# Operands ahead of z rows, and the silu of z behind the last exponential

## The chip, the core and the metric

The kernel runs on one core of a Trainium2 chip. The metric is the device time of one launch in microseconds; the median of three runs of the kernel before is 2038.41.

## The reference, cut to what matters

The model is a two-layer trunk (mixers and a squared-relu MLP over a context and a latent sequence) followed by a second block on 256 tokens of width 1024: a gated delta rule, a SwiGLU, a dilated attention and another SwiGLU. The change lies in the gated delta rule:

```python
def _gated_deltanet(h, w_in, conv_w, a_log, dt_bias, norm_w, w_out):
    proj = h @ w_in                                   # 1024 -> q, k, v (conv + silu), z, a, b
    qkv = silu(causal_depthwise_conv(proj[..., :3072], conv_w))
    z = proj[..., 3072:4096]
    ...
    o = _chunk_gated_delta_rule(q, k, v, g, beta)     # 8 heads, 128 x 128
    o = o * rsqrt(mean(o * o) + eps)
    o = o * norm_w * silu(z)
    return o @ w_out
```

Inside the rule, for each chunk: `gc = cumsum(g)`, `decay = exp(gc_i - gc_j)` under a causal mask, a unit lower triangular matrix `a = I + strict(k k^T * beta * decay)`, its inverse applied to `v * beta` and `k * beta * exp(gc)`, the masked product `q k^T * decay`, and the state passed from chunk to chunk. All of it is in float32.

## The kernel before

Everything is laid out by hand: each engine has a program of its own, written as Python generators that issue instructions and yield, and the order on an engine is the order in which its generators are advanced. Engines meet only through semaphores. Weights of 1 MB come by SyncE's queue into three slots (RAW); ScalarE writes the rounded high part (WHI), VectorE the rest (WLO), each in two halves, and TensorE makes three products per tile of weights.

In the delta rule's stage the kernel works on chunks of 128 tokens, two of them, and on 8 heads in two sets of four: four groups (`GROUPS`), each with 128 x 512 tiles. Two streams are woven one step against one step: `pe_rest`, `act_rest`, `dve_rest`, `pool_rest` on one side (convolved projections, then the z projection, then the operands), and `pe_inverses` and its companions on the other, which build the inverse by doubling blocks. The last two levels and a half of the inverse run beside z and operands. A level has three steps of four blocks, one for each group: a product c (16 matmuls with 64 columns, tiles AR and XN, emptied by ScalarE into R), a product d (R and AR, emptied by VectorE into AR) and a turn t (transposes of AR with CF, emptied by ScalarE into AR).

The operands (`pe_operands`) have two steps for each group. The first, `osum`, is four matmuls that spread the running sums of g over a bank; VectorE subtracts into PMD (L96), ScalarE takes the exponential of PMD (for the second chunk one more exponential, straight from the bank). The second, `op`, takes three banks at once, turns keys and values and multiplies keys by queries; ScalarE copies the keys with a scale into X (X2 and X3 are two tiles shown as X), VectorE scales the values into X and multiplies the products by the exponential into XR.

PSUM has eight banks. In this stage the z rows use the ring `gring` of banks 0 to 3, one for each of the four blocks of z (two column halves, two row tiles). Inverse and operands share the ring of banks 5, 6 and 7: whoever takes a bank waits (`wait_free`) until the work three takes earlier has been emptied. A z row is 12 matmuls with 512 columns; eight rows make z, two for each block, the second of which completes it. Where a row begins a new tile of weights, the two split halves of the next tile are issued on ScalarE and VectorE. When a block of z is complete, ScalarE takes its silu into AR and GpSimd multiplies it by the norm's weight (`z` in `pool_rest`), which the output of the rule needs much later (`pool_outgate`).

ScalarE's silu and its exponential live in different function tables, so ScalarE loads a table wherever one follows the other.

Behind this stage `pe_chunks` sets the ring to banks 5, 6, 7, 2, 3, 4 and runs the value products, states and outputs; ScalarE's first instruction there copies the first value product.

Of the kernel before, what the change touches and what calls it, by code (L numbers as in the profile page):

```python
# [113 lines left out]
class Ring:  # L114
# [8 lines left out]
    def next(self):  # L123
        self.n += 1
        return self.banks[(self.n - 1) % len(self.banks)]
# [56 lines left out]
def program(nc, T, out):  # L182
    ctx = ExitStack()
    with ctx:
# [126 lines left out]
        def wait_free(key):  # L311

            had = banks.before.get(key)
            if had is None or pe.eng is None:
                return
            for s in signals:
                if ("free", had) in s.at:
                    pe.wait_ge(s, ("free", had))
                    return
            raise KeyError(had)  # L320
# [93 lines left out]
        def row_steps(ws, tls, apart):  # L414


            steps = [((c, w), ti) for c, w in enumerate(ws) for ti in tls]
            return sorted(steps, key=lambda s: s[1] if s[0][0] >= len(ws) - apart else -1)

        def pe_rows(key, ws, tls, lhs, need, r=gring, apart=0):  # L420
            n, nk = ws[0][5], sum(w[3] for w in ws)
            for (c, w), ti in row_steps(ws, tls, apart):
                t = use(*w)
                hi, lo = t.of(t.hi), t.of(t.lo)
                if c == 0:
                    banks.take((key, ti), r)
                    wait_free((key, ti))
                o = banks.of((key, ti))[:, 0:n]
                for k in range(t.nk):
                    kk = t.k0 - ws[0][2] + k  # L430
                    pe.wait_ge(dve_w, ("lo", t.i, 2 * k // t.nk))
                    need(kk, ti)
                    lh, ll = lhs(kk, ti)
                    m = pe.matmul3(o, lh, ll, hi[:, k, :], lo[:, k, :], kk == 0, kk == nk - 1)
                said = [("used", t.i)] if ti == tls[-1] else []
                if c == len(ws) - 1:
                    said.append(("acc", key, ti))
                if said:
                    m.then_inc(pe_gemm, *said)
                yield  # L440
# [7 lines left out]
        def act_rows(key, ws, tls, evac=None, apart=0, late=False):  # L448
            for (c, w), ti in row_steps(ws, tls, apart):
                split_with(act_splits, ws, tls, c, ti, late)  # L450
                if c == len(ws) - 1 and evac:
                    evac(ti)
                yield

        def dve_rows(key, ws, tls, evac=None, apart=0, late=False):
            for (c, w), ti in row_steps(ws, tls, apart):
                split_with(dve_splits, ws, tls, c, ti, late)
                if c == len(ws) - 1 and evac:
                    evac(ti)
                yield  # L460

        def pool_rows(key, ws, tls, evac=None):
            for c, w in enumerate(ws):
                for ti in tls:
                    if c == len(ws) - 1 and evac:
                        evac(ti)
                    yield
# [195 lines left out]
        def normed(t):  # L663
            def need(k, ti):
                pe.wait_ge(dve_tn, ("lo", t, ti, k // 4))
            return need

        def rows_of(t):
            def lhs(k, ti):
                hi, lo, cs = block(t, ti)  # L670
                return hi[:, k, cs], lo[:, k, cs]
            return lhs
# [1414 lines left out]
        TLS = (2, 3)  # L2087
# [606 lines left out]
        def z_spec(c):  # L2694
            return spec("gdn_w_in_2", 0, 0, 8, 3072 + 512 * c, 512)
# [5 lines left out]
        def pe_rest():  # L2701
            qn, ops = pe_l2(0), pe_operands()
            for n, c in enumerate(CONVS):
                for f, _ in enumerate(pe_conv(c)):
                    if n >= ALONE:
                        if n > ALONE:
                            next(qn, None)
                        yield
                if n == 0:
                    pe_ab()  # L2710
                elif n == 1:
                    pe_abturn()
                elif n == 4:
                    pe_sums()
                if n < ALONE:
                    yield
            run(qn)
            for c in range(2):
                for i, _ in enumerate(pe_rows(("z", c), z_spec(c), TLS, rows_of("gdn"), normed("gdn"))):
                    if 4 * c + i >= 2:  # L2720
                        next(ops)
                    yield
            yield from ops

        def act_z(c):
            def evac(ti):
                act.wait_ge(pe_gemm, ("acc", ("z", c), ti))
                act.act(ZS[:, ti - 2, 512 * c:512 * c + 512], banks.of((("z", c), ti)), ACT.Silu).then_inc(
                    act_gd, ("free", (("z", c), ti)), ("z", c, ti))
            return evac  # L2730

        def act_rest():
            qn, ops = act_l2(0), act_operands()
            for n in range(12):
                act_splits(conv_tile(n))
                if n == 5:
                    act_sums()
                if n >= 1:
                    act_conv(CONVS[n - 1])
                if n > ALONE:  # L2740
                    next(qn, None)
                if n >= ALONE:
                    yield
                if n >= 2:
                    act_convsilu(CONVS[n - 2])
                if n == 2:
                    act_gates_of_rule()
                if n > ALONE:
                    next(qn, None)
                yield  # L2750
            run(qn)
            for c in range(2):
                for i, _ in enumerate(act_rows(("z", c), z_spec(c), TLS, act_z(c))):
                    if (c, i) == (0, 0):
                        act_conv(CONVS[11])
                        act_convsilu(CONVS[10])
                    if (c, i) == (0, 1):
                        act_convsilu(CONVS[11])
                    if 4 * c + i >= 2:
                        next(ops)  # L2760
                    yield
            yield from ops

        def dve_rest():
            for r in RAWSb:
                dve.memset(r[:, 0:3], 0.0).then_inc(dve_gd, "pads")
            qn, ops = dve_l2(0, 128.0), dve_operands()
            for n in range(12):
                dve_splits(conv_tile(n))
                if n == 1:  # L2770
                    dve_ab()
                elif n == 2:
                    dve_abturn()
                elif n == 5:
                    dve_sums()
                elif n == 6:
                    dve_ratesums()
                if n > ALONE:
                    next(qn, None)
                if n >= ALONE:  # L2780
                    yield
                if n >= 1:
                    dve_conv(CONVS[n - 1])
                if n == 3:
                    dve_gates_of_rule()
                if n > ALONE:
                    next(qn, None)
                yield
            run(qn)
            for c in range(2):  # L2790
                for i, _ in enumerate(dve_rows(("z", c), z_spec(c), TLS)):
                    if (c, i) == (0, 0):
                        dve_conv(CONVS[11])
                    if 4 * c + i >= 2:
                        next(ops)
                    yield
            yield from ops

        def pool_rest():
            qn = pool_l2(0)  # L2800
            for n in range(12):
                if n > ALONE:
                    next(qn, None)
                if n >= ALONE:
                    yield
                if n > ALONE:
                    next(qn, None)
                yield
            run(qn)

            def z(c):
                def evac(ti):
                    z4 = h4(ZS[:, ti - 2, 512 * c:512 * c + 512])
                    pool.wait_ge(act_gd, ("z", c, ti))
                    pool.tt(z4, z4, mid(GNW, 4), ALU.mult).then_inc(pool_gd, ("z", c, ti))
                return evac
            for c in range(2):
                for _ in pool_rows(("z", c), z_spec(c), TLS, z(c)):
                    yield
            yield  # L2820
            yield


        S1, VN = NB, TB
# [846 lines left out]
```

## Time and profile before

| what | value |
|---|---|
| runs | 2035.04, 2038.41, 2038.45 us; median 2038.41 |
| span of the profiled execution | 2034.6 us; the page gives no time of it beside the span, and the fastest run is 0.4 above it |
| busy | TensorE 1862.9 us (92%), VectorE 1230.9 (60%), ScalarE 927.5 (46%), GpSimd 380.1 (19%) |
| chain that ended last | PE 74%; DVE 9%; ACT 7%; DMA 5%; issue 3%; POOL 2% |
| mean granted clock of TensorE | 0.952 of full |

The chain is the work that ended last, followed back from the end of the span; an engine's share in it says how much of the span would move with that engine. The granted clock is 1.00 at 2.4 GHz and 0.50 at 1.2 GHz. The stage in question lies between about 1235 and 1455 us of the span, the z rows between about 1364 and 1422.

### The profile page before, as it was taken

The numbers are of one execution on the slowest core, as the hardware profiler recorded it, in microseconds if no ns is written. First come the engines' busy times: TensorE is split into PE (matmuls) and PEld (weight loads), VectorE is DVE, ScalarE is ACT, GpSimd is POOL, SyncE is SP. The second block draws the span as 40 slices with busy tenths as digits, with TensorE's granted clock in tenths as the row PEclk, the third lists the DMA queues.
The fourth block names the chain that finished last, engine by engine and source line by source line (L and its number), as shares of the span: only waits on it lengthen the run. The fifth ranks groups of instructions, "written<-read, shape, count | busy, mean of one in ns | idle before, by whom it ended". The sixth has DMA issues, their size and how long they took to land.

```text
span 2034.6 us, 26541 instructions
## 1 busy us (share of the span) xinstructions
PE 1862.9 (92%) x10825; PEld 1533.9 (75%) x10825; DVE 1230.9 (60%) x1701; ACT 927.5 (46%) x1433; POOL 380.1 (19%) x428
## 2 busy tenths in 40 slices
PE   5879977999999999886989998899899999989999
PEld 2766655777788778674768888898778877777887
DVE  2554557666677556557366666764477746557774
ACT  3543434344455444453344446445444435454442
POOL 2120122221132112112021112212211104311110
PEclk9898987899999999998789998999999999999999
DMA  8452554355556566442255654321155554414554
GB/s 286 128 205 99 205 153 145 124 176 178 185 169 207 190 229 222 155 139 62 64 193 186 193 177 142 91 84 62 63 174 192 177 196 166 166 53 147 193 188 135
DMA packets 218245, 320.44 MB, mean 157 GB/s; under 512 B 8582, under 2 KB 123978, under 8 KB 217740
## 3 DMA queue, kind: packets, MB, share of 16 engines
q1 hardware_dynamic: 212916, 308.97, 46.6%
q0 software_dynamic: 1744, 6.03, 0.9%
q10 hardware_dynamic: 3464, 3.75, 0.6%
q8 instruction: 86, 1.41, 0.3%
q14 instruction: 35, 0.29, 0.0%
HBM read 317.68 MB, written 1.05 MB: 157 GB/s over the span
## 4 chain that ended last, share of the span: by engine, by line
PE 74%; DVE 9%; ACT 7%; DMA 5%; issue 3%; POOL 2%; SPq 0%; ACTq 0%; DVEq 0%; POOLq 0%
PE ps L69 72%; PE ps L77 3%; DVE WLO L86 3%; DMA RAW<-in_w_up_dram 2%; ACT WHI L80 1%; DMA RAW<-in_w_in_dram 1%; DMA RAW<-in_w_mod_dram 1%; DVE AR L86 1%; ACT AR L80 1%; ACT PMD L80 1%; DVE TT L86 1%; POOL SM L86 1%; DVE PMD L86 1%; ACT L80 1%; ACT TT L80 1%
## 5 line engine op out<-in xcount | busy, mean ns | idle before, releaser
L86 DVE TENSOR_TENSOR WLO<-RAW,WHI 128x1024 fp32r<-128x1024 f32 (+2 forms) x498 | 604.1, 1254 | 323.2 <-ACT WHI L80 322.9
L80 ACT ACTIVATE WHI<-RAW 128x1024 fp32r<-128x1024 f32 (+2 forms) x498 | 482.0, 1017 | 408.8 <-PE ps L69 312.7
L69 PE MATMUL ps<-TT,WHI 128*128 128x512 f32 (+1 forms) x1808 | 580.7, 381 | 12.2 <-DVE TT L86 7.0
L69 PE MATMUL ps<-TT,WLO 128*128 128x256 f32 x1632 | 430.7, 282 | 0.0
L69 PE MATMUL ps<-WHI,TT 128*128 128x512 f32 (+2 forms) x1200 | 372.9, 384 | 27.1 <-DVE WLO L86 23.3
L69 PEld LDWEIGHTS ps<-TT,WHI 128*128 128x128 f32 x1808 | 323.6, 192 | 72.3 <-issue 12.2
L69 PE MATMUL ps<-WHI,ARR 128*128 128x512 f32 x1120 | 354.9, 393 | 7.4 <-DVE ARR L86 4.3
L69 PEld LDWEIGHTS ps<-TT,WLO 128*128 128x128 f32 x1632 | 313.2, 192 | 14.7
L69 PEld LDWEIGHTS ps<-WHI,TT 128*128 128x128 f32 x1200 | 225.4, 194 | 78.7 <-DVE WLO L86 29.3
L69 PEld LDWEIGHTS ps<-WHI,ARR 128*128 128x128 f32 x1120 | 210.2, 188 | 58.9 <-issue 9.2
L69 PE MATMUL ps<-WLO,TT 128*128 128x512 f32 (+2 forms) x600 | 225.2, 375 | 0.0
L69 PE MATMUL ps<-WLO,ARR 128*128 128x512 f32 x560 | 218.2, 390 | 0.0
L86 POOL TENSOR_TENSOR AR<-AR 128x512 f32<-128x512 f32 x70 | 85.2, 1217 | 528.3 <-ACT ARR L80 298.8
L80 ACT ACTIVATE AR<-ps 128x256 f32<-128x256 f32 (+3 forms) x183 | 81.5, 466 | 145.1 <-PE ps L69 77.4
L99 DVE TENSOR_REDUCE AR<-ps 128x256 f32<-128x512 f32 x184 | 125.7, 685 | 34.0 <-PE ps L69 33.2
L69 PEld LDWEIGHTS ps<-WLO,TT 128*128 128x128 f32 x600 | 116.7, 194 | 16.6
L86 POOL TENSOR_TENSOR XR<-XR,AR 128x512 f32<-128x512 f32 (+1 forms) x50 | 72.0, 1443 | 271.3 <-DVE AR L86 251.7
L69 PEld LDWEIGHTS ps<-WLO,ARR 128*128 128x128 f32 x560 | 105.2, 188 | 20.9
L86 POOL TENSOR_TENSOR SM<-SM 128x1 f32<-128x1 f32 (+4 forms) x87 | 75.0, 863 | 121.9 <-DVE SM L93 54.2
L77 PE MATMUL ps<-CF,AR 128*128 128x128 f32 (+2 forms) x392 | 64.1, 289 | 33.3 <-DVE AR L86 12.4
L80 ACT ACTIVATE AR<-AR 128x512 f32<-128x512 f32 (+3 forms) x88 | 53.0, 605 | 89.5 <-DVE AR L99 85.0
L77 PEld LDWEIGHTS ps<-CF,AR 128*128 128x128 f32 (+2 forms) x392 | 47.9, 149 | 45.2 <-issue 24.7
(198 smaller groups left out, 1870.8 us busy)
## 6 DMA issues: line engine op xcount, KB each, us to landing
RAW<-in_w_mod_dram SPq DMA_DIRECT2D x48, 1024.0 KB, 5.6
RAW<-in_w_up_dram SPq DMA_DIRECT2D x48, 1024.0 KB, 5.5
RAW<-in_w_down_dram SPq DMA_DIRECT2D x48, 1024.0 KB, 5.2
RAW<-in_ffn_w_in_dram SPq DMA_DIRECT2D x44, 1024.0 KB, 5.1
RAW<-in_w_in_dram SPq DMA_DIRECT2D x20, 1024.0 KB, 5.5
RAW<-in_ffn_w_out_dram SPq DMA_DIRECT2D x20, 1024.0 KB, 5.1
RAW<-in_dil_w_in_dram SPq DMA_DIRECT2D x18, 1024.0 KB, 4.9
RAW<-in_gdn_w_in_dram SPq DMA_DIRECT2D x16, 1024.0 KB, 5.6
```

What stands on the lines that cost most here:

```text
L69: return Made(None if self.eng is None else self.eng.matmul(o, l, r, start=start, stop=stop))
L77: return Made(None if self.eng is None else self.eng.transpose(o, i, idn))
L80: return Made(None if self.eng is None else self.eng.activation(o, i, f, **k))
L86: return Made(None if self.eng is None else self.eng.tensor_tensor(o, a, b, op))
L99: return Made(None if self.eng is None else self.eng.tensor_reduce(o, i, AX.X, op, **k))
```

## The change

On TensorE, ScalarE and VectorE each step that held a z row and then an operand step now issues the operand step first and the z row second. The first two z rows have no operand step beside them. ScalarE no longer takes the silu of a block when the block is complete; the four silus are issued behind the last operand step, in steps of their own. GpSimd's four multiplications follow them, in steps 11 to 14 of its stream.

```diff
@@ pe_rest
             for c in range(2):
-                for i, _ in enumerate(pe_rows(("z", c), z_spec(c), TLS, rows_of("gdn"), normed("gdn"))):
+                rows = pe_rows(("z", c), z_spec(c), TLS, rows_of("gdn"), normed("gdn"))
+                for i in range(4):
                     if 4 * c + i >= 2:
                         next(ops)
+                    next(rows)
                     yield
             yield from ops
@@ act_rest
             for c in range(2):
-                for i, _ in enumerate(act_rows(("z", c), z_spec(c), TLS, act_z(c))):
+                rows = act_rows(("z", c), z_spec(c), TLS)
+                for i in range(4):
+                    if 4 * c + i >= 2:
+                        next(ops)
+                    next(rows)
                     if (c, i) == (0, 0):
                         act_conv(CONVS[11])
                         act_convsilu(CONVS[10])
                     if (c, i) == (0, 1):
                         act_convsilu(CONVS[11])
-                    if 4 * c + i >= 2:
-                        next(ops)
                     yield
             yield from ops
+            for c in range(2):
+                for ti in TLS:
+                    act_z(c)(ti)
+                    yield
@@ dve_rest
             for c in range(2):
-                for i, _ in enumerate(dve_rows(("z", c), z_spec(c), TLS)):
+                rows = dve_rows(("z", c), z_spec(c), TLS)
+                for i in range(4):
+                    if 4 * c + i >= 2:
+                        next(ops)
+                    next(rows)
                     if (c, i) == (0, 0):
                         dve_conv(CONVS[11])
-                    if 4 * c + i >= 2:
-                        next(ops)
                     yield
             yield from ops
@@ pool_rest
+            for _ in range(10):
+                yield
             for c in range(2):
-                for _ in pool_rows(("z", c), z_spec(c), TLS, z(c)):
+                for ti in TLS:
+                    z(c)(ti)
                     yield
-            yield
-            yield
```

TensorE at the first `op` step, before: the product c of a level (AR, XN), the z row (WHI, WLO with TT), then the turns and products of the operands (CF, AR and AR).

```order
L69 MATMUL ps<-AR,XN 128x64 x16
L69 MATMUL ps<-WHI,TT 128x512
L69 MATMUL ps<-WLO,TT 128x512
L69 MATMUL ps<-WHI,TT 128x512 x2
L69 MATMUL ps<-WLO,TT 128x512
L69 MATMUL ps<-WHI,TT 128x512 x2
L69 MATMUL ps<-WLO,TT 128x512
L69 MATMUL ps<-WHI,TT 128x512 x2
L69 MATMUL ps<-WLO,TT 128x512
L69 MATMUL ps<-WHI,TT 128x512
L77 MATMUL ps<-CF,AR 128x128 x2
L69 MATMUL ps<-AR 128x128
```

The same place on TensorE now.

```order
L69 MATMUL ps<-AR,XN 128x64 x16
L77 MATMUL ps<-CF,AR 128x128 x2
L69 MATMUL ps<-AR 128x128
L77 MATMUL ps<-CF,AR 128x128 x2
L69 MATMUL ps<-AR 128x128
L77 MATMUL ps<-CF,AR 128x128 x2
L69 MATMUL ps<-AR 128x128
L77 MATMUL ps<-CF,AR 128x128 x2
L69 MATMUL ps<-AR 128x128
L69 MATMUL ps<-WHI,TT 128x512
```

The operand step has moved ahead of the z row, so it now follows the inverse's product directly, and the inverse's next product (R, AR) follows the z row.

ScalarE at the third sum, before: the copies of a product c (R), the split of the next weights (WHI), silu of a z block (AR from ps, 512 columns), the two exponentials (PMD), silu of the next z block, the keys' copy (X).

```order
L80 ACTIVATE R<-ps 128x256 x4
L80 ACTIVATE WHI<-RAW 128x1024 x2
L80 ACT_TABLE_LOAD
L80 ACTIVATE AR<-ps 128x512
L80 ACT_TABLE_LOAD
L80 ACTIVATE PMD<-ps 128x512
L80 ACTIVATE PMD<-PMD 128x512
L80 ACT_TABLE_LOAD
L80 ACTIVATE AR<-ps 128x512
L80 ACTIVATE X_51<-ps,AR 128x128 x4
```

ScalarE now, from the same copies to the end of the stage (R from ps with 512 columns is an exponential; of the eight at the end the first four are the silus of z, the rest the first copies of the value products).

```order
L80 ACTIVATE R<-ps 128x256 x4
L80 ACTIVATE PMD<-ps 128x512
L80 ACTIVATE PMD<-PMD 128x512
L80 ACTIVATE WHI<-RAW 128x1024 x2
L80 ACTIVATE X_51<-ps,AR 128x128 x4
L80 ACTIVATE AR<-ps 128x8x32 x4
L80 ACTIVATE R<-ps 128x512
L80 ACTIVATE PMD<-PMD 128x512
L80 ACTIVATE R<-ps 128x256 x4
L80 ACTIVATE X_51<-ps,AR 128x128 x4
L80 ACT_TABLE_LOAD
L80 ACTIVATE AR<-ps 128x512 x8
```

The exponentials stand ahead of the split, the table loads between are gone, and one load with the four silus stands behind the last copy of keys.

VectorE at the third sum, as a piece of the difference: the exponents' input (PMD), the rest of the weight split (WLO) and the subtractions that empty a product d (AR from AR and ps).

```order
 L86 TENSOR_TENSOR XN<-AR,CF 128x512 x2
-L86 TENSOR_TENSOR WLO<-RAW,WHI 128x1024 x2
 L96 SCALAR_TENSOR_TENSOR PMD<-ps,AR,CF 128x128 x4
+L86 TENSOR_TENSOR WLO<-RAW,WHI 128x1024 x2
 L86 TENSOR_TENSOR AR<-AR,ps 128x8x32 x4
```

The weight split has moved from ahead of the exponents' input to right ahead of the subtractions.

## Rows read from the trace of the kernel before

**Rows 1.** TensorE's waits, 1376 to 1436: waited for, us in total, times, longest.

```profile
PE ps L69 <- ACT X L80: 3.7, 3, 1.2
PE ps L77 <- ACT X L80: 1.2, 1, 1.2
```

**Rows 2.** TensorE's timeline, 1378 to 1427: start, us, instruction, count, idle before.

```profile
1378.97 3.68 PE L69 MATMUL ps<-AR,XN 128*128 128x64 f32 x32
...
1382.46 0.48 PE L69 MATMUL ps<-WHI,TT 128*128 128x512 f32 x1
...
1385.30 0.38 PE L77 MATMUL ps<-CF,AR 128*128 128x128 f32 x2
1385.52 0.39 PE L69 MATMUL ps<-AR 128*128 128x128 f32 x2
...
1388.46 3.79 PE L69 MATMUL ps<-R,AR 128*128 128x64 f32 x32 [1.23 <-ACT X L80]
1392.06 0.48 PE L69 MATMUL ps<-WHI,TT 128*128 128x512 f32 x1
...
1395.80 1.04 PE L77 MATMUL ps<-CF,AR 128*128 128x128 f32 x8
...
1398.53 0.47 PE L69 MATMUL ps<-WHI,TT 128*128 128x512 f32 x1
...
1404.55 5.87 PE L69 MATMUL ps<-AR,XN 128*128 128x64 f32 x32 [1.23 <-ACT X L80]
1410.17 0.77 PE L69 MATMUL ps<-WHI,TT 128*128 128x512 f32 x1
...
1414.18 1.05 PE L69 MATMUL ps<-CF,AR 128*128 128x128 f32 x8
1415.07 4.01 PE L69 MATMUL ps<-R,AR 128*128 128x64 f32 x32
1418.89 0.48 PE L69 MATMUL ps<-WHI,TT 128*128 128x512 f32 x1
...
1424.91 1.97 PE L77 MATMUL ps<-CF,AR 128*128 128x128 f32 x16 [1.23 <-ACT X L80]
1426.72 1.06 PE L69 MATMUL ps<-CF,AR 128*128 128x128 f32 x8
```

**Rows 3.** Busy by stretch: length, then PE, PEld, DVE, ACT, POOL, granted clock, DMA.

```profile
1386.00:1388.00 2.00, 1.23 (x12) 1.04 (x10) 0.73 (x3) 0.83 (x4) 1.27 (x1) 1.00 0.00 0
...
1405.90:1412.60 6.70, 6.70 (x28) 6.22 (x28) 1.96 (x3) 3.09 (x6) 2.56 (x2) 0.50 0.01 2
```

**Rows 4.** ScalarE's timeline, 1382 to 1441.

```profile
1382.69 0.38 ACT L80 ACTIVATE R<-ps 128x256 f32<-128x256 f32 x1 [0.51 <-PE ps L69]
1383.09 1.28 ACT L80 ACT_TABLE_LOAD   x1
...
1388.28 2.02 ACT L80 ACTIVATE WHI<-RAW 128x1024 fp32r<-128x1024 f32 x2
...
1416.43 0.60 ACT L80 ACTIVATE PMD<-ps 128x512 f32<-128x512 f32 x1 [0.15 <-DVE PMD L96]
1416.93 0.62 ACT L80 ACTIVATE PMD<-PMD 128x512 f32<-128x512 f32 x1
...
1440.14 0.60 ACT L80 ACTIVATE AR<-ps 128x512 f32<-128x512 f32 x1 [4.82 <-PE ps L69]
```

**Rows 5.** VectorE's timeline, 1411 to 1417.

```profile
1411.82 2.36 DVE L86 TENSOR_TENSOR WLO<-RAW,WHI 128x1024 fp32r<-128x1024 f32 x2 [2.38 <-ACT WHI L80]
1415.27 1.13 DVE L96 SCALAR_TENSOR_TENSOR PMD<-ps,AR,CF 128x128 f32<-128x128 f32 x4 [1.09 <-PE ps L69]
1416.32 0.41 DVE L86 TENSOR_TENSOR AR<-AR,ps 128x256 f32<-128x256 f32 x1
```

**Rows 6.** GpSimd's timeline, 1415 to 1447.

```profile
1415.06 1.27 POOL L86 TENSOR_TENSOR AR<-AR,SM 128x512 f32<-128x512 f32 x1 [3.27 <-ACT AR L80]
...
1446.91 0.20 POOL L93 TENSOR_SCALAR SM<-SM 128x4 f32<-128x4 f32 x1 [23.02 <-DVE SM L99]
```

## The prediction, made before the changed kernel was run

> **What bounds the kernel now.** Read the page first: TensorE is busy 92% of the span and has 74% of the chain that ended last, so an edit counts only where TensorE stands still or runs slowly. The diff touches one stage, and the next view is TensorE's list of waits there, [rows 1]: four waits of 1.2 us for ScalarE's instructions that write X, which are the scaled copies of the turned keys (ACT, `act_operands`, L80). The timeline of TensorE, [rows 2], puts them in the program. I call the last levels of the inverse C4, D4, T4, C5, D5, T5, C6, D6 (four blocks each, one per group), the operand steps S0 to S3 (sums) and O0 to O3 (turns and key-query products), and the z rows Z1 to Z8. The order before is Z3 S0 C4, Z4 O0 D4, Z5 S1 T4, Z6 O1 C5, Z7 S2 D5, Z8 O2 T5, S3 C6, O3 D6. The cause is PSUM: inverse and operands rotate through three banks (5, 6, 7), O takes all three at once, and the inverse step right behind it has to wait until ScalarE has copied the keys out. The reader should see that a z row, which has banks of its own (0 to 3), stands ahead of the pair and not between.
>
> The third view is the granted clock, [rows 3]: full (1.00) across the first such wait, half (0.50, the 1.2 GHz level) from 1405.9 to 1412.6, just behind the second.
>
> **What goes.** All from [rows 2], at the times of the profiled execution. The pairs of O start 0.22 us apart (1385.30, 1385.52) while a pair lasts 0.38, so a wait shown as 1.23 behind O costs 1.23 + 0.16 = 1.39 us of start time. It stands behind O0 (to 1388.46), O1 (to 1404.55) and O2 (to 1424.91): 3 x 1.39 = 4.17. T4 lasts 1398.53 - 1395.80 = 2.73, T5 without a sum ahead of it 1426.72 - 1424.91 = 1.81: T4 loses 0.92, because S1 has just taken a bank that VectorE must empty. D5 lasts 1418.89 - 1415.07 = 3.82 against D4's 1392.06 - 1388.46 = 3.60: 0.22 for the same reason. In the new order a z row of 2.84 us (1382.46 to 1385.30) stands between each of these pairs, longer than the 1.39. VectorE's work behind O lasts longer than ScalarE's copy (the scaled values, four instructions of the size of the row at 1415.27, 1.13; then a masked product of 512 columns, at most twice the 0.41 of 256, [rows 5]), but with 0.2 of delay it ends 2.2 us behind O, still inside 2.84. So all of it is hidden: **5.31 us** go. The fourth wait, O3 to D6, has no z row left and stays.
>
> **What comes.** The same swap puts O directly behind an inverse step, and O needs the last three banks of that step emptied.
> - C4 to O0: the last copy of C4 runs on ScalarE from 1382.69 for 0.38 [rows 4], while TensorE could have gone on at 1382.46 [rows 2]. With 0.04 to wake it: 0.65.
> - T4 to O1: on ScalarE the order is now exponential, weight split, T4's copies. From the end of S1: VectorE starts 0.20 later and takes 1.13 (as 1415.27 does behind S2, [rows 2, 5]), the exponential 0.62, the two split halves 2.02 [rows 4], so about 3.9 with their overlap. T4 starts at 2.84, its fourth block needs the first one's bank, free at 4.3; it runs to 4.7 and is copied by 5.3. O1 starts at 5.35 where 2.84 + 1.81 = 4.65 was possible: 0.70.
> - D5 to O2, the largest: VectorE's order is now exponent's input, two residual halves of the weight split, D5's subtractions. From the end of S2: VectorE to 1.33, ScalarE's two exponentials 1.12 (1416.43 to 1417.55, [rows 4]) to 2.48, split to 4.5 with its first half at 3.5, the residual halves 2.36 [rows 5] to 5.9. D5 runs from 2.84 with 0.9 a block and could begin its fourth at 5.54; the first bank is free at 5.9 + 0.41 [rows 5]. That is 0.79, and the last subtraction ahead of O2 another 0.66: 1.45.
> Sum 2.80. Below, each of the three could be nothing if an engine comes round earlier; above, each could be 1.39, which is what the copies cost now, and D5's 2 x 1.39. I take the worked values, as all their durations have rows. Net of waits: 5.31 - 2.80 = **2.51 us gained**.
>
> **The clock.** At half clock C5 took 1410.17 - 1404.55 = 5.62 against C4's 3.49, and Z7 1414.18 - 1410.17 = 4.01 against 2.84: 2.13 + 1.17 = 3.30 us [rows 2, 3]. It began behind a stretch with a wait of 1.2 us and narrow matmuls (64 columns, whose 0.11 us each is as long as that of 128 columns) around it; the same wait at 1387.24 and the one at 1423.7 left the clock full. In the new order O1 and C5 have a z row of 512 columns between them and no wait, so I let the 3.30 go. But D5 with its two new waits (1.45 in about 5 us of narrow work) is at least as thin as the place where it fell. I expect a shorter half-clock stretch there, ended by the wide row Z8, at half the former price: 1.65. Bounds: 0 and 3.30.
> The Trainium skill, "TensorE: Matmul & The Clock Gate", section "A second HAM failure mode: psum-queue depth-cycling", says that short idles between groups of matmuls that cycle through PSUM banks make the clock fall and rise again and again. The trace agrees at 1404.55 and not at 1387.24. By that rule alone the new waits bring the whole 3.30 back, which is the second rival below.
>
> **The silu.** ScalarE drops seven table loads of 1.28 [rows 4], one of them in the next stage, and adds one; TensorE waited for none of them [rows 1]. The burst of one load and four evictions of 0.60 now runs behind O3's key copy: 1.28 + 4 x 0.60 = 3.7 at most. ScalarE is idle for 4.82 there before the first value product arrives [rows 4], because D6 is still running, so it is hidden with about 1.1 us to spare. GpSimd's four multiplications, 1.27 each [rows 6], begin with the first silu (about 1437.2 in old times) and end near 1442.3; its next work starts at 1446.91 after 23.02 idle [rows 6]. Cost 0. Without that cover each microsecond late would be one at the first value copy. The z banks 2 and 3 are taken again only behind the first value products, whose copy starts at 1440.14, while the burst would be over by 1439.0: also covered. The load that falls away in the next stage had been waited out: 0.
>
> **Sum.** 2.51 + 3.30 - 1.65 = 4.16 us. From S3 on, the order is as before and TensorE leads, so the gain is carried to the end. On the profiled execution, whose span is 2034.6 us (the page gives no other time of it; the fastest run is 0.4 above), this makes 2030.4; on the median of the runs, 2038.41, which is 3.8 above the span, 2034.2, which is the forecast. Its own range is 2032.2 (new waits half as long, half clock for 1.0) to 2036.3 (new waits one and a half times as long, half clock for 2.3).
>
> **Rivals.**
> - Half clock stays. It falls behind D5 or at O3 and D6, and costs the old 3.30: gain 2.51, 2035.9. For it: a free choice of moment shown by 1387.24 against 1404.55, and new waits; against: Z8 is wide and follows at once.
> - The evictions only trade places. ScalarE or VectorE comes round later than worked out (each of the four new waits at 1.39, 5.56 in all), so the waits give -0.25, and the half clock costs the same: 2038.7, no change. For it: ScalarE and VectorE have the weight split right in front of the evictions; against: all the durations are known.
> - All gone: no new half clock, new waits at half: 5.31 - 1.40 + 3.30 = 7.2, 2031.2.
> - Slower: the clock falls at D5 and stays half through O2, Z8, T5, S3, C6, O3 and D6, about 1.8 + 2.8 + 1.8 + 0.9 + 3.5 + 1.8 + 3.6 = 16.2 us, and through the 14 us of value products behind it. At C5's ratio 5.62 / 3.49 = 1.61 that costs 30 x 0.61 = 18 against 5.8 gained: about 2050. It decides once more than 5.8 / 0.61 = 9.5 us run at half. Against it: Z7 brought the clock back before.
> - Held banks. The Trainium skill, "PSUM — Partial Sum Buffer", section "Summary: rules for kernel authors", says to empty PSUM promptly. Here that would mean value products waiting for z banks, as a mechanism of this kernel: the wait would have to eat the 1.1 us of slack and then delay the chain by up to the burst, 3.7 - 1.1 = 2.6: 2036.8. The idle 4.82 speaks against it.
>
> **Chances.** Forecast with its short half clock 0.42; half clock as dear as before 0.23; trade 0.10; all gone 0.16; slower 0.06; held banks 0.03. The bound for "no change" is 0.2%, 4.1 us, and the forecast stands just on it: half of its 0.42 lies beyond, all of "all gone", and a share of the half-clock case where the runs before had more such stretches than the profiled one, as their times suggest. Faster 0.49, within 0.2% 0.44, slower 0.07. The range 2031.0 to 2038.5 leaves out the slow case, some of the trade and the best of "all gone".
>
> **What would show it.** O followed by a 512-wide z row, no wait for X behind O0, O1, O2, one behind O3. New waits of TensorE for R or AR copies ahead of O0 (0.65), O1 (0.7) and twice around D5 (1.45), the latter for VectorE. C5 at 3.5 and Z7 at 2.8 us, and the granted clock 1.00 there; half clock, if any, at O2 and Z8. S3 about 6 us earlier without half clock, 4 with. One table load and four evictions between O3's copy and the first value copy, which still waits for TensorE. Wrong would be: a wait behind O that is still there, a first value copy that waits for ScalarE itself, or a stage before Z3 or behind D6 that changes its length.

## The result and the profile after

| what | before | after |
|---|---|---|
| runs, side by side on one chip | 22, median 2038.18 us | 22, median 2031.22 us (2021.73 to 2039.69) |
| ratio after / before, 95% interval | | 0.9963 [0.9953, 0.9974] |
| profiled execution | span 2034.6 us | 2034.83 us, span 2033.0 us |
| mean granted clock of TensorE | 0.952 | 0.950 |

The ratio is worth 7.5 us (5.3 to 9.6), where 4.16 was forecast. The two profiled spans differ by 1.6 us only. Both numbers are true, and the way from one to the other is the subject of this case.

First the waits. TensorE's list for the same stretch as [rows 1] (waited for, us in total, times, longest), after:

```profile
PE ps L77 <- ACT R L80: 1.2, 2, 0.7
PE ps L69 <- ACT X L80: 1.2, 1, 1.2
PE ps L69 <- DVE AR L86: 0.7, 1, 0.7
PE ps L77 <- DVE AR L86: 0.6, 1, 0.6
PE ps L77 <- ACT AR L80: 0.6, 1, 0.6
```

Of the four waits for X one is left, and shorter ones for R and AR have come; of the two for R one, 0.56 ahead of O3, stood in before too. TensorE's timeline after puts them in the program, as [rows 2] did before (start, us, instruction, count, idle before); z rows are left out:

```profile
1369.15 1.10 PE L69 MATMUL ps<-R,AR 128*128 128x64 f32 x8 [0.37 <-DVE AR L86]
...
1378.28 3.68 PE L69 MATMUL ps<-AR,XN 128*128 128x64 f32 x32
...
1382.64 0.41 PE L77 MATMUL ps<-CF,AR 128*128 128x128 f32 x2 [0.68 <-ACT R L80]
...
1387.18 3.68 PE L69 MATMUL ps<-R,AR 128*128 128x64 f32 x32
...
1394.39 2.12 PE L77 MATMUL ps<-CF,AR 128*128 128x128 f32 x16
...
1397.08 0.41 PE L77 MATMUL ps<-CF,AR 128*128 128x128 f32 x2 [0.57 <-ACT AR L80]
...
1401.63 3.68 PE L69 MATMUL ps<-AR,XN 128*128 128x64 f32 x32
...
1408.83 2.79 PE L69 MATMUL ps<-R,AR 128*128 128x64 f32 x24
...
1412.29 1.10 PE L69 MATMUL ps<-R,AR 128*128 128x64 f32 x8 [0.68 <-DVE AR L86]
...
1414.00 0.41 PE L77 MATMUL ps<-CF,AR 128*128 128x128 f32 x2 [0.61 <-DVE AR L86]
...
1418.55 1.91 PE L77 MATMUL ps<-CF,AR 128*128 128x128 f32 x16
1420.30 1.06 PE L69 MATMUL ps<-CF,AR 128*128 128x128 f32 x8
...
1425.77 0.66 PE L77 MATMUL ps<-CF,AR 128*128 128x128 f32 x2 [0.56 <-ACT R L80]
...
1430.56 5.33 PE L69 MATMUL ps<-R,AR 128*128 128x64 f32 x32 [1.23 <-ACT X L80]
1435.68 3.73 PE L69 MATMUL ps<-X,AR 128*128 128x128 f32 x16
...
1454.05 0.47 PE L69 MATMUL ps<-WHI,TT 128*128 128x512 f32 x1 [1.22 <-DVE TT L86]
```

D4 (1387.18) and C5 (1401.63) follow their z rows without a wait; O0, O1, the fourth block of D5 and O2 wait 0.68, 0.57, 0.68 and 0.61. C5 lasts 3.68 where it lasted 5.87 in [rows 2]: at full clock. S3 starts at 1420.30, which is 6.42 earlier than before, 0.69 of it because this execution entered the stage earlier (1369.15 against 1369.84 in the profile before). But D6 at 1430.56 lasts 5.33 and the first value products 3.73, where they took 3.79 and 2.00 before: the half clock has gone from C5 to here. The same place in the timeline of before:

```profile
1432.18 0.41 PE L77 MATMUL ps<-CF,AR 128*128 128x128 f32 x2 [0.56 <-ACT R L80]
...
1435.37 3.79 PE L69 MATMUL ps<-R,AR 128*128 128x64 f32 x32 [1.23 <-ACT X L80]
1438.99 2.00 PE L69 MATMUL ps<-X,AR 128*128 128x128 f32 x16
```

After, the half clock begins with O3 itself (0.66 for a pair that takes 0.41 before), so behind the wait of 0.56 and ahead of the one of 1.23. The granted clock of two stretches, as [rows 3] (the third number from the end):

```profile
1399.70:1405.10 5.40, 5.40 (x42) 5.04 (x41) 2.44 (x5) 1.66 (x5) 1.26 (x1) 1.00 0.33 128
...
1432.60:1439.20 6.60, 6.60 (x32) 6.60 (x32) 1.26 (x3) 1.88 (x4) 4.86 (x4) 0.50 0.00 0
```

ScalarE's timeline around the burst of silus, as the end of [rows 4]:

```profile
1429.37 1.14 ACT L80 ACTIVATE X<-ps,AR 128x128 f32<-128x128 f32 x4 [3.75 <-PE ps L69]
1430.53 1.28 ACT L80 ACT_TABLE_LOAD   x1
1431.82 2.07 ACT L80 ACTIVATE AR<-ps 128x512 f32<-128x512 f32 x4
1437.74 0.60 ACT L80 ACTIVATE AR<-ps 128x512 f32<-128x512 f32 x1 [3.85 <-PE ps L69]
```

Load and silus end at 1433.89, and the first value copy still waits 3.85 for TensorE. GpSimd's four multiplications, as [rows 6]:

```profile
1432.49 4.96 POOL L86 TENSOR_TENSOR AR<-AR,SM 128x512 f32<-128x512 f32 x4 [25.83 <-ACT AR L80]
1445.36 0.20 POOL L93 TENSOR_SCALAR SM<-SM 128x4 f32<-128x4 f32 x1 [7.90 <-DVE SM L99]
```

They are over 7.9 us before GpSimd's next work.

### The profile page after: what moved, and what is told of

Its sections match the earlier page's. It is cut to its first block, busy times and chain, and to the rows that moved or that the text cites. A ratio compares the mean times of both kernels' runs of the same rounds, so it can differ in the third digit from the quotient of the medians.

```text
span 2033.0 us, 26536 instructions
## 1 busy us (share of the span) xinstructions
PE 1866.0 (92%) x10825; PEld 1537.6 (76%) x10825; DVE 1231.7 (61%) x1701; ACT 919.2 (45%) x1427; POOL 381.3 (19%) x428
## 4 chain that ended last, share of the span: by engine, by line
PE 74%; DVE 9%; ACT 7%; DMA 5%; issue 3%; POOL 2%; SPq 0%; ACTq 0%; DVEq 0%; POOLq 0%
PE ps L69 71%; PE ps L77 3%; DVE WLO L86 3%; DMA RAW<-in_w_up_dram 2%; ACT WHI L80 2%; DMA RAW<-in_w_mod_dram 1%; DMA RAW<-in_w_in_dram 1%; DVE AR L86 1%; ACT AR L80 1%; ACT PMD L80 1%; DVE TT L86 1%; POOL SM L86 1%; DVE PMD L86 1%; ACT L80 1%; ACT TT L80 1%
## 5 line engine op out<-in xcount | busy, mean ns | idle before, releaser
L69 PE MATMUL ps<-TT,WHI 128*128 128x512 f32 (+1 forms) x1808 | 579.7, 380 | 12.1 <-DVE TT L86 7.1
```

The source lines that it names most:

```text
L69: return Made(None if self.eng is None else self.eng.matmul(o, l, r, start=start, stop=stop))
```

## How the experiments are read

Entry and exit of the stage are two rows of TensorE that every kernel here has: the last block of R and AR with its 0.37 of idle time (1369.15 after), and the first product with WHI behind the 1.2 us wait for TT (1454.05 after). Their distance is the length of the stage in one execution, free of what lies before and behind it. It matters, because the entry alone moved between 1360.89 and 1373.82 from profile to profile with the same instructions ahead of it. Three places at half clock occur inside, besides a short one in Z8 in two kernels with added products:

- A: C5 and Z7 (behind O1), 3.30 us in [rows 2];
- B: the last block of D5, O2 and Z8;
- C: D6 and the first value products, in the first profile of after O3 as well.

| profiled kernel | entry | exit | length | half clock |
|---|---|---|---|---|
| before | 1369.84 | 1455.60 | 85.76 | A |
| before, a second profile | 1370.62 | 1459.67 | 89.05 | A, C |
| silus late alone | 1368.41 | 1457.45 | 89.04 | A, C |
| before, products behind O0 to O3 | 1364.99 | 1449.74 | 84.75 | Z8 only |
| before, products behind O1 | 1360.89 | 1448.92 | 88.03 | Z8; C |
| before, products behind O3 | 1370.57 | 1456.35 | 85.78 | A |
| after | 1369.15 | 1454.05 | 84.90 | C |
| after, a second profile | 1363.00 | 1445.97 | 82.97 | B |
| after, a third profile | 1366.71 | 1449.69 | 82.98 | B |
| swap alone | 1370.91 | 1453.50 | 82.59 | B, short |
| after, products behind O3 | 1369.11 | 1452.06 | 82.95 | B |
| after, products at D5 | 1367.16 | 1451.86 | 84.70 | C |
| after, split later | 1373.82 | 1456.04 | 82.22 | C |
| split later, products behind O3 | 1369.50 | 1448.45 | 78.95 | none |

## The experiments

**1. The kernel before once more.** No edit.

> The kernel before, unchanged, as a second set of runs and a second profile. Theory (the gain of 7 us is 2.5 us of waits and the rest clock, and the profile of before had a cheap draw of the clock): ratio 1.000 within 0.1%, the same waits of 1.23 behind O0, O1, O2, O3, and half clock in the stage (1370 to 1455 us) again, but at another place or for another length than 1405.9 to 1412.6. Rival (the clock in the stage is the same in every execution): half clock at the same place for the same 6.8 us.

Ratio 1.0008 [0.9996, 1.0020], 12 runs. Its profile (TensorE's timeline at C5 and at D6) has what the first one had not:

```profile
1405.34 5.55 PE L69 MATMUL ps<-AR,XN 128*128 128x64 f32 x32 [1.23 <-ACT X L80]
...
1436.18 5.66 PE L69 MATMUL ps<-R,AR 128*128 128x64 f32 x32 [1.23 <-ACT X L80]
1441.64 3.43 PE L69 MATMUL ps<-X,AR 128*128 128x128 f32 x16
```

The same wait of 1.23 behind O3, with the same instructions, leaves the clock at full in one execution (D6 3.79) and is followed by half clock in the next (5.66). Place C costs 89.05 - 85.76 = 3.29 here. A is where it was and C has come, so neither of the two theories is the whole. The profile on which the prediction rested shows one of two places, and the cheaper of two executions.

**2. The swap alone.** After, but ScalarE's silu and GpSimd's multiplication stay where a block of z is complete:

```diff
-                rows = act_rows(("z", c), z_spec(c), TLS)
+                rows = act_rows(("z", c), z_spec(c), TLS, act_z(c))
...
-                for ti in TLS:
-                    z(c)(ti)
+                for _ in pool_rows(("z", c), z_spec(c), TLS, z(c)):
                     yield
```

> The changed kernel with the silus and the norm's weight back where the blocks of z are complete; operands still ahead of z rows. Theory (the swap on TensorE gives the whole gain, table loads stand beside it): 6 to 8 us faster than before, like the changed kernel. Rival (the gain needs the silu out of ScalarE's way): under 3 us faster, with new waits of TensorE for the copies of C4 or T5 behind a silu and its table load.

Ratio 0.9978 [0.9962, 0.9994]: 4.5 us (1.2 to 7.7) of the gain, between what the two theories asked for. Its waits are those of after and one more (TensorE's list, 1376 to 1436, one row):

```profile
PE ps L69 <- ACT R L80: 0.7, 1, 0.7
```

It is C4's fourth block, held up because a silu stands ahead of C4's copies on ScalarE. The interval reaches past the ratios of after, so the size of what the late silus add is not settled by the times; the wait of 0.7 is.

**3. The late silus alone.** Before, with the silus and multiplications as in after (the lines of the change on `act_z` and `pool_rest`, without the swap).

> The kernel before with only the silus moved behind the last exponential and the norm's weight behind them; z rows still ahead of operands. Theory: within 1 us of before, the four waits of 1.23 for X unchanged. Rival (table loads are what the change saved): 4 to 7 us faster.

Ratio 0.9999 [0.9986, 1.0012]; all four waits of 1.23 stay, and the first value copy still waits for TensorE:

```profile
1435.23 2.07 ACT L80 ACTIVATE AR<-ps 128x512 f32<-128x512 f32 x4
1441.52 0.60 ACT L80 ACTIVATE AR<-ps 128x512 f32<-128x512 f32 x1 [4.22 <-PE ps L69]
```

Six table loads fewer on balance (26 in the span where before has 32) are worth nothing that the runs can tell from zero: TensorE had not waited for them.

**4. The clock without the swap.** Before, and behind each O five 512-column products into bank 4, which is free there; nothing reads them, so the output is that of before.

```diff
+        def pe_fill(n):
+            if "fill" not in banks.had.values():
+                banks.take("fill", oring)
+                wait_free("fill")
+            for _ in range(n):
+                m = pe.matmul(banks.of("fill"), TH[:, 0:128], TH[:, 0:512], True, True)
+            m.then_inc(pe_op, ("free", "fill"))
...
+                if gi in (0, 1, 2, 3):
+                    pe_fill(5)
```

> The kernel before with five wide matmuls (512 columns, result unused, bank 4) issued behind each of O0 to O3, inside the 1.39 us in which TensorE waits for the key copy. They do no work, so the waits keep their length. Theory (the larger part of the gain is clock that fell at these waits): 4 to 6 us faster than before, with the granted clock full from 1385 to 1440. Rival (the clock is worth no more than the 1.65 of the prediction, the waits themselves cost more than worked out): 0 to 2 us faster.

Ratio 0.9979 [0.9969, 0.9990]. The time that TensorE lost behind each O is still lost, now spent on products that nobody needs, and yet the kernel is about 4.3 us faster. Its timeline at O1 and C5, and at D5:

```profile
1398.21 1.39 PE L69 MATMUL ps<-TT 128*128 128x512 f32 x5
1399.68 3.79 PE L69 MATMUL ps<-AR,XN 128*128 128x64 f32 x32
...
1409.66 2.00 PE L69 MATMUL ps<-R,AR 128*128 128x64 f32 x16 [0.75 <-ACT PMD L80]
1411.47 0.67 PE L69 MATMUL ps<-WHI,TT 128*128 128x512 f32 x1
```

C5 is at full clock. TensorE then comes to D5 earlier than before and meets a new wait of 0.75 for the exponentials; a short stretch of half clock follows in Z8. A and C are gone, and a part of the gain is given back there.

**5. One place at a time.** The same products behind O1 alone, and behind O3 alone (`gi in (1,)` and `gi in (3,)` in the diff above).

> Kernel before, and behind the products of O1 alone TensorE issues five 512-column products into the spare bank, whose result nothing reads (1.2 us of work in a wait of 1.3 us). Theory A (the half clock behind O1 is set off by that wait and is one of two such places): C5 takes about 3.5 us instead of 6.9, the wait behind O1 keeps its length, the last step D6 may still be at half clock, and the kernel comes out 3 to 3.6 us faster than before, ratio about 0.9983. Theory B (what counts is the sum of all waits, the place is chance): the half clock only moves a little later and the time stays within 1 us, ratio 0.9995 to 1.0005.

> Kernel before, and the five products into the spare bank only behind the products of O3. Theory A: D6 takes 3.6 to 3.8 us and the first value products 1.8 to 2.0 us in the profile, C5 still 6.5 to 7; the kernel gains what D6 loses in those executions in which it falls to half clock, 2 to 3.5 us, ratio 0.9983 to 0.999. Theory B (D6 at half clock in one profile of before was chance and rare): within 0.5 us of before.

Behind O1: ratio 0.9991 [0.9981, 1.0000], less than Theory A asked for. C5 is at 3.79, but D5 has the new wait (0.76) and Z8 the half clock, so T5 starts only 0.99 earlier, counted from the entry (54.08 against 55.07); C stays. Behind O3: 0.9980 [0.9966, 0.9993], as Theory A expected; C5 is slow as before (5.61), D6 and the value products are not:

```profile
1405.27 5.61 PE L69 MATMUL ps<-AR,XN 128*128 128x64 f32 x32 [1.23 <-ACT X L80]
...
1434.64 1.40 PE L69 MATMUL ps<-TT 128*128 128x512 f32 x5
1436.12 3.79 PE L69 MATMUL ps<-R,AR 128*128 128x64 f32 x32
1439.74 2.00 PE L69 MATMUL ps<-X,AR 128*128 128x128 f32 x16
```

So place C, which the first profile of before does not show, is real in the timed runs of before: some 4 us (1.4 to 6.9) come from products that stand at that place alone. Its price in one profile is 3.29.

**6. The kernel after, twice more.** No edit.

> The changed kernel, unchanged, with a second profile. Theory (its weak place is now the wait behind O3, where before had a second one behind O1): 6 to 8 us faster than before; C5 at full clock again, and half clock in the stage once or not at all, at O2 and Z8 or from O3 to the first value products. Rival (the first profile of it was typical in every part): half clock from O3 to the value products for 10 us again.

> The kernel after once more, beside the three above on one chip, as the yardstick for the one with the products ahead of D5's fourth block. Both theories: ratio 0.996 to 0.9975 against before; C5 3.6 to 3.8 us at full clock in this profile too; one half-clock stretch in the stage, at D5, O2 and Z8 or at O3 and D6.

Ratios 0.9971 [0.9955, 0.9986] and 0.9958 [0.9944, 0.9972]: 5.9 and 8.6 us, on both sides of the first measurement. In both profiles the half clock stands at B and not at C. The third profile, from D5's last block to the value products:

```profile
1409.87 1.93 PE L69 MATMUL ps<-R,AR 128*128 128x64 f32 x8 [0.68 <-DVE AR L86]
1412.41 0.66 PE L77 MATMUL ps<-CF,AR 128*128 128x128 f32 x2 [0.60 <-DVE AR L86]
...
1419.06 1.91 PE L77 MATMUL ps<-CF,AR 128*128 128x128 f32 x16
...
1429.46 3.79 PE L69 MATMUL ps<-R,AR 128*128 128x64 f32 x32 [1.23 <-ACT X L80]
1433.08 2.00 PE L69 MATMUL ps<-X,AR 128*128 128x128 f32 x16
```

D5's last block takes 1.93 where it took 1.10 in the first profile, and from it to T5 pass 9.19 against 6.26 (1412.29 to 1418.55): B costs 2.93. The second profile has 1.90 and 9.16 there, so 2.90. From O3 to the exit pass 23.42 (1426.27 to 1449.69) against 28.28 (1425.77 to 1454.05): C costs 4.86 in the first profile, where O3 is part of it.

**7. The new waits and the last wait.** After, with the weight split of three of the four tiles one step later on ScalarE and VectorE, so that D5's subtractions don't stand behind it; the same with five products behind O3; and after itself with these.

```diff
-                    next(rows)
+                    if 4 * c + i < 2:
+                        next(rows)
+                    elif i % 2:
+                        next(rows)
+                        next(rows)
```

> The changed kernel with the weight split and its residual issued one step later on ScalarE and VectorE (behind the keys' copy and the masked product), for three of the four tiles. Theory (the new waits at T4 to O1 and around D5 come from the split in front of the evictions): those waits fall from 0.57 + 0.68 + 0.61 us to what an eviction takes, no wait ahead of D5's fourth block; 1 to 2 us faster than the changed kernel. Rival: the split meets other evictions there (C5's masks, D4's subtractions) and the gain is under 0.5 us.

> The kernel with the later split and five wide matmuls without use behind O3, inside the wait of 1.39 us that is left. Theory: no half clock between 1375 and 1450 us, 3 to 5 us faster than the changed kernel, 10 to 12 us faster than before, and the smaller scatter of the two. Rival (clock at O3 is rare): like the later split alone.

> The changed kernel with five wide matmuls without use behind O3 only. Theory (half clock from O3 on costs 4.5 us where it comes, in about half of the executions): 2 to 3 us faster than the changed kernel, D6 at 3.6 us and the two first value products at 1.84. Rival (it comes in every execution of the changed kernel): 4 to 5 us faster; or it is rare: under 1 us.

| kernel | ratio to before | half clock |
|---|---|---|
| split later | 0.9974 [0.9960, 0.9987] | C |
| split later, products behind O3 | 0.9952 [0.9934, 0.9970] | none |
| after, products behind O3 | 0.9960 [0.9946, 0.9974] | B |

The later split takes D5's wait away (32 products in one piece of 3.68) and 0.2 from T4; the others ahead of O0, O1 and O2 stay, though the expectation let them shrink. Either cure alone leaves the time within the interval of after, so the 1 to 3 us expected of them cannot be told from nothing (the later split has 0.9974 where after beside it has 0.9971), and in the profile of each the half clock stands at the other place. Both together have none in the stage:

```profile
1408.98 3.68 PE L69 MATMUL ps<-R,AR 128*128 128x64 f32 x32
1413.26 0.41 PE L77 MATMUL ps<-CF,AR 128*128 128x128 f32 x2 [0.60 <-DVE AR L86]
...
1428.22 3.79 PE L69 MATMUL ps<-R,AR 128*128 128x64 f32 x32
1431.84 2.00 PE L69 MATMUL ps<-X,AR 128*128 128x128 f32 x16
```

With a median of 2026.94 this kernel has the lowest time here, 9.8 us under before (6.1 to 13.4, six runs). That it beats after is likely from the stage (78.95 against 82.97 to 84.90), but that is one profile, and the two intervals overlap.

**8. Cure B alone.** After, two products ahead of D5's fourth block and two ahead of O2.

> Kernel after, and two 512-column products into the spare bank ahead of D5's fourth block and two ahead of O2, which stand in its waits of 0.68 and 0.61 us. Theory A (the two short waits in a row set off the new half-clock stretch): D5's fourth block 1.0 us, O2 to T5 4.6 us in place of 6.7, D6 may be at half clock instead; 1 to 2.5 us faster than after, so a ratio against before of about 0.9955. Theory B (the clock falls there for what stood earlier): D5's fourth block still 1.9 us and the time that of after, 0.9965 to 0.997.

Ratio 0.9968 [0.9956, 0.9980] in five runs, and that of after beside it 0.9958: no gain is seen, against Theory A, though the intervals overlap and one of 1 us is not excluded. The first half of Theory A holds: D5's last block is back at 1.10 and O2 at full clock. But C is at half in its place:

```profile
1410.32 1.10 PE L69 MATMUL ps<-R,AR 128*128 128x64 f32 x8 [0.16 <-DVE AR L86]
...
1428.37 4.76 PE L69 MATMUL ps<-R,AR 128*128 128x64 f32 x32 [1.23 <-ACT X L80]
1432.92 3.73 PE L69 MATMUL ps<-X,AR 128*128 128x128 f32 x16
```

Its stage (84.70) is as long as that of the first profile of after (84.90).

## Why the prediction was right and where it failed

**The waits: right in kind and nearly in size.** All three waits behind O0, O1 and O2 went, and the one behind O3 stayed. The new ones show as 0.68, 0.57, 0.68 and 0.61 of idle time. They had been worked out in start times, as 0.65 (C4 to O0), 0.70 (T4 to O1) and 1.45 (D5 to O2); in start times they cost 0.87 (4.36 for 3.49), 0.88 (2.69 for 1.81) and 1.57 (5.17 for 3.60), 3.32 where the sum had 2.80. Most of the difference comes back in O0, O1, O2, D4 and T5, which are 0.06 to 0.08 shorter each (O0 1.71 instead of 1.77). The check without the clock: before without A is 85.76 - 3.30 = 82.46, after without C 84.90 - 4.86 = 80.04, without B 82.98 - 2.93 = 80.05. The net of the waits is 2.41; 2.51 was forecast. In the first profile S3 came 5.73 earlier from the entry, where 5.31 - 2.80 + 3.30 = 5.81 follows from the terms. The reason given for O1's wait holds only in part: with the split moved away T4 to O1 still takes 2.47 (1399.07 to 1401.54), so 0.66 of the 0.88 is no matter of the split.

**The silu: right.** It cost nothing that can be seen in the run with the late silus alone (0.9999), and the first value copy waited for TensorE in both orders. The Trainium skill, "PSUM — Partial Sum Buffer", section "Summary: rules for kernel authors", asks for prompt emptying. Here the silus held the z banks until 1433.89 and no row of TensorE waits for one, so that rival fell. Together with the swap, moving them even takes a wait of 0.68 off C4.

**The clock: the step that failed.** It read one profiled execution as the price of every execution: 3.30 regained at C5, 1.65 lost again, nothing behind D6. Four things were wrong in it.

- It took from "the one at 1423.7 left the clock full" that such a wait is harmless, and did not weigh the fourth wait, O3 to D6, for before at all. In two of three profiles in which TensorE's order is that of before, D6 and the value products run at half clock, for 3.29. Before thus loses (3 x 3.30 + 2 x 3.29) / 3 = 5.5 us to A and C on average, not 3.30.
- After, the new stretch is dearer than half of the old: B 2.93 and 2.90, C 4.86, 3.6 on average and not 1.65.
- The place: B was forecast (O2 and Z8) and is in two of three profiles; in the first it was C, which stood only in a rival.
- "the gain is carried to the end" put what lies behind the exit at nothing, and a length that changes behind D6 was one of the prediction's own signs of being wrong. From the exit to the end of the span pass 579.0, 579.7 and 578.8 in those three profiles, 579.0, 577.7 and 577.3 in those of after: 1.2 less on average. Each has one more stretch at half clock there, between 1474 and 1496; in the two profiles with B it lasts 3.4 instead of 6.8 us.

By these profiles the clock gives 5.5 - 3.6 = 1.9 in the stage and 1.2 behind it, 3.1 where 1.65 was forecast, and the waits 2.4: 5.5 in all. In the stage alone it is 4.3 (87.95 against 83.62, the means of three), close to the forecast 4.16, but by luck: the two wrong prices, each some 2 us too low, nearly cancel. The 5.5 only touches the lower end of the measured 5.3 to 9.6. The remaining 2 us are not found: three profiles of each kernel are few where the stage of one and the same kernel differs by up to 3.3 us, and whether the timed runs of before have both places more often than two in three is open.

**The rivals.** "All gone" gives 2031.2, and the median is 2031.22, but its mechanism is not what happened: the new waits are there at full size, and each profile of after has its half clock. The near agreement is chance. "Half clock stays ... behind D5 or at O3 and D6", the first in the list, describes all three profiles of after; it went wrong in the price of before, as the forecast did. "The evictions only trade places", "slower" and "held banks" have no row that speaks for them: the new waits cost 3.32 and not 5.56, and the half clock ended within three steps.

**Why the clock falls where it does.** The runs show what goes with it: a wait of 0.6 to 1.2 of idle time among narrow products, at or shortly ahead of the fall. With wide products in that wait, and nothing else changed, the place stayed at full clock in all seven cases in the table (A twice, B once, C four times), while of the 19 such places without them 14 were at half. For C that is a cure of the fall behind the wait of 1.23; products behind O3 come too late for one that begins with O3, as in the first profile of after. The fall is no property of one place: in the order of after, each of the seven profiles with such a place left has exactly one of B and C, C where B was cured and B where C was, and with A cured Z8 fell. That a cure moves the fall is likely and not shown, as each of these is one profile and B and C change places without a cure too. The Trainium skill, "TensorE: Matmul & The Clock Gate", section "A second HAM failure mode: psum-queue depth-cycling", has short idles between groups that cycle through PSUM banks, there of 512-column products, bring the clock down and up again. Profiles and experiments agree with it in kind; as a forecast of a single place it fails, as D6 at 3.79 and 5.66 behind the same wait shows. What decides between them in one execution is open.

## What to carry to other kernels

A wait of a microsecond in a stretch of narrow matmuls can have two prices, its own length and the clock behind it, and the second can be the larger one and is not the same in every execution: profile a kernel several times before a stretch at half clock, or its absence, goes into a sum. Compare stage lengths between two fixed rows, not spans. When the clock is cured at one place, look at the others, for the fall may stand there next: curing D5 in after brought no gain that could be seen, while curing O3 in before brought some 4 us though A stayed.

## What the runs showed of the hardware that was not expected

- Five products of 512 columns behind each of O0 to O3, whose result nobody reads, made the kernel before faster by 0.2% (0.9979 [0.9969, 0.9990]), placed in time that was idle.
- The same instructions at the same wait ran at 3.79 or at 5.66 us (D6), depending on the execution; and 42 products in after's 1399.70 to 1405.10 were at 1.00, while D6 and the value products thirty microseconds later (1432.60 to 1439.20) were at 0.50.
- ScalarE's table load starts 0.02 behind the end of the copy before it (1430.51 to 1430.53) and the silu 0.01 behind its 1.28. The Trainium skill, "ScalarE: Activation LUTs", section "What ACT_TABLE_LOAD costs", puts a switch at about 2.66 us, with the draining of the engine. Here 1.31 is all that the switch took between two instructions, and the measurement decides.
